# Memory cross-attention: softmax of three heads begun around the last query slot, the fourth head with its own root

## The chip, the cores and the metric

One core of one Trainium2 chip runs the whole program in one launch. The metric is device time in microseconds (us); lower is better. The kernel before was timed in three runs: 2620.62, 2627.58 and 2631.18 us, median 2627.58.

## The reference, cut to what matters

A first block (gated recurrence, long convolution, mixture of experts) is followed by two layers of a second block on 256 tokens of width 1024. Each layer is: FFN, a mixer, attention to a memory of 256 rows, FFN. The change is in the attention to the memory, four heads of 256 columns:

```
q = rms_norm(x) @ x_wq            # 256 x 1024, in four heads of 256
q = q * rsqrt(mean(q*q) + eps)    # over the 256 columns of a head; the gains lie in the keys
p = softmax(q @ k.T / 16)         # 256 x 256 a head; k and v were made earlier
x = x + concat(p @ v) @ x_wo
```

## The kernel before, in words

The five engines run programs of their own, each in the order written, and wait on counted semaphores. Weights come in slots of 1 MB: SP loads slot n into one of four ring buffers (L3088) when the slot four before it has been cut. Each slot is cut into a high and a low part (ACT copies the high part, L1543; DVE subtracts for the low part, through the helper at L2083), each into one of two buffers, and TensorE multiplies three products of high and low parts (`three`, L635, weights stationary; `three_rows`, L641, activations stationary). `cut_ahead(cutter, (x_q, i))` on ACT or DVE waits until slot x_q i has been multiplied and then cuts the slot two further on: for i = 2 output slot x_o 0, for i = 3 output slot x_o 1.

The stage of the change, once a layer, runs on TensorE so: four query slots, 48 matmuls each (`dense`), with the transposes of the row scales (`rs_row`, L683) between slots 1 and 2; the column sums of the squared queries, 8 one-column matmuls a head (L1486), with the scores of head 0 (L1474) ahead of the last head's; the scores of heads 1 to 3; per head the transposes of the probabilities (L1498); per head the attention (L1506); then the output projection in row pairs (L641). `dense` has a hook `middle`, called between its two halves of 24 matmuls.

Around it, DVE scales the queries out of PSUM (L2083), and ACT squares them (L2048). When all four heads' sums are there, ACT takes one root over eight columns (L2052); DVE inverts it and makes two scales (L2881 to L2884). Per head DVE reduces the maximum (L2899) and multiplies it by the scale, ACT makes the Exp (L2058), with row sums, and DVE divides (`divide`, L2889, L2893). ACT copies the turned probabilities to SBUF (L1532), DVE copies out the attended values (L2908).

The small PSUM banks are four, used in turn in the order that `small_plan` lists; `XB.claim` of an entry waits until the entry four before it has been read, by the engine that the plan names for it. So the order of the plan is also an order of waits. The keys and values are loaded by POOL's queue (L2920, semaphore kv_in).

```python
if g >= 4 and self.reader[g - 4]:
    pe.wait_ge(self.sems[self.reader[g - 4]], self.count[g - 4])
```

Of the kernel before, what the change touches and what calls it, by code (L numbers as in the profile page):

```python
# [19 lines left out]
ALU = mybir.AluOpType  # L20
# [15 lines left out]
LAYERS = 2  # L36
# [201 lines left out]
def small_plan():  # L238
# [42 lines left out]
    for l in range(LAYERS):  # L281
        seam(f"norm_ffn1{l}")
        for i in range(4):
            add("dve", "ffn1", l, i)
        seam(f"norm_mix{l}")
        add("act", "rs_row", f"norm_mix{l}")

        add("act", "kk_norm", l)
        for i in range(2):
            add("act", "lora", l, 0, i)  # L290
        for tt in range(TT):
            add("dve", "kk_tr", l, tt)
# [12 lines left out]
        add("act", "av_tr", l, 1)  # L305
        for step in range(8):
            if step < 6:
                add("dve", "score", l, step)
            if step > 1:
                add("act", "prob_tr", l, step - 2)  # L310
        for q in range(HP):
            add("act", "att", l, q)
        add("act", "pool", l)
        for tt in range(TT):
            add("dve", "att_share", l, tt)
        def turned(tt, names):
            for x in names:
                add("dve" if x == "b" else "act", "rw_tr", l, tt, x)

        turned(0, "abkv")  # L320
        for tt in range(TT):
            for x, r in (("A", "dve"), ("AT", "dve"), ("mean", "dve"), ("P2", "act"), ("P2T", "act"), ("BT", "dve"),
                         ("Q2", "dve"), ("P4", "act"), ("P4T", "act"), ("var", "act"), ("CT", "dve"), ("Q4", "dve"),
                         ("P8", "act"), ("DT", "dve"), ("Q8", "dve"), ("rs", "dve"), ("TR", "act"), ("X1", "act"),
                         ("BV", "act"), ("Q32", "dve"), ("bonus", "dve"), ("WU", "act")):
                if x in ("mean", "var", "rs"):
                    if tt:
                        add(r, x, l, 0)
                elif x != "bonus" or tt == 0:
                    for p in range(2):  # L330
                        add(r, x, l, tt, p)
            if tt == 0:
                turned(1, "a")
            for c in range(4 - tt):
                add("dve", "M", l, tt, c)
            add("dve", "R", l, tt)
            if tt == 0:
                turned(1, "bkv")
            add("act", "Y", l, tt)
        for x, r in (("mean", "dve"), ("var", "act"), ("rs", "dve")):  # L340
            add(r, x, l, 1)
        seam(f"norm_cross{l}")
        add("act", "rs_row", f"norm_cross{l}")
        add("act", "xnorm", l, "q", 0)
        for h in range(4):
            add("act", "xscore", l, h)
        for h in range(4):
            add("act", "xprob_tr", l, h)
        for h in range(4):
            add("dve", "xatt", l, h)  # L350
        seam(f"norm_ffn2{l}")
        for i in range(4):
            add("dve", "ffn2", l, i)
# [4 lines left out]
def program(nc, A, out):  # L358
    ctx = ExitStack()
    with ctx:  # L360
# [83 lines left out]
        XB = Banks(small_plan(), psx, x_read, [(which, l, 3) for l in range(LAYERS) for which in ("ffn1", "ffn2")])  # L444

        def slot_of(key):

# [169 lines left out]
        def _(pe):  # L617
# [456 lines left out]
            for l in range(LAYERS):  # L1074
# [381 lines left out]
                     between=early_turns(f"norm_cross{l}", "mix_rows"))  # L1456
                turn_piece(f"norm_cross{l}", "mix_rows", l, 2)

                for i in range(4):
                    if i == 0:  # L1460
                        dense((("x_q", l), 0), mn_cut, after_seam=f"norm_cross{l}",
                              last_turn=lambda: turn_piece(f"norm_cross{l}", "mix_rows", l, 3))
                    else:
                        dense((("x_q", l), i), mn_cut)
                    if i == 1:
                        rs_row(f"norm_cross{l}")
                b = XB.claim(pe, ("xnorm", l, "q", 0))

                def x_score(hd):

                    o = m2(XB.claim(pe, ("xscore", l, hd)))
                    for it in range(TT):
                        for c in range(2):
                            mm = pe.matmul(o[:, it, :], xq[:, 2 * hd + c, it * P:(it + 1) * P], xk[:, 2 * hd + c, :],  # L1474
                                           start=(c == 0), stop=(c == 1))
                    done(mm)

                for hd in range(4):
                    if hd == 3:
                        pe.wait_ge(S(f"kv_in{l}"), 80)  # L1480
                        x_score(0)
                    pe.wait_ge(S("x_sq"), 4 * l + hd + 1)
                    for it in range(TT):
                        j = 2 * hd + it
                        for c in range(2):
                            mm = pe.matmul(b[:, j:j + 1], sqq[:, 2 * hd + c, it * P:(it + 1) * P], ones[:, 0:1],  # L1486
                                           start=(c == 0), stop=(c == 1))
                    if hd == 2:
                        done(mm)
                mm.then_inc(S("x_normed"), 1)  # L1490
                for hd in range(1, 4):
                    x_score(hd)
                for hd in range(4):
                    pe.wait_ge(S("xprob"), 4 * l + hd + 1)
                    b = XB.claim(pe, ("xprob_tr", l, hd))
# [5 lines left out]
                for hd in range(4):  # L1501
                    b = m2(XB.claim(pe, ("xatt", l, hd)))
                    XB.was_read(pe, ("xprob_tr", l, hd))
                    for c in range(2):
                        for mt in range(2):
                            mm = pe.matmul(b[:, c, :], xv[:, mt, (2 * hd + c) * P:(2 * hd + c + 1) * P],  # L1506
                                           xpT[:, hd, mt, :], start=(mt == 0), stop=(mt == 1))
                    done(mm)

                def heads_cut(tt, k):  # L1510
                    if tt == 0 and k % 2 == 0:
# [15 lines left out]
        def _(act):  # L1527
# [360 lines left out]
            for l in range(LAYERS):  # L1888
# [164 lines left out]
                for hd in range(4):  # L2053
# [8 lines left out]
                for hd in range(4):  # L2062
                    b = x_ready(act, "xprob_tr", l, hd)
                    read(copy(xpT[:, hd, :, :], m2(b)))
                cut_acts(xo, mn_hi)
                cross_to_ffn(f"norm_ffn2{l}", l)
                ffn("ffn2", l)
# [7 lines left out]
        def _(dve):  # L2075
# [546 lines left out]
            for l in range(LAYERS):  # L2622
# [250 lines left out]
                    dread(tt_(piece(i), DB.bank(((part, l), i))[:, :], piece(i), ALU.add))  # L2873

                mix_to_cross(f"norm_cross{l}", lambda i: evict("mix_rows", "mix_out", i), l)
                for i in range(4):
                    b = m2(d_ready(dve, (("x_q", l), i)))
                    dread(tt_(xq[:, 2 * i:2 * i + 2, :], b, by_token, ALU.mult))
                    cut_ahead(cutter, (("x_q", l), i))
                XB.was_read(dve, ("xnorm", l, "q", 0))  # L2880
                dve.reciprocal(r16, r16)  # L2881
                dve.drain()
                dve.tensor_scalar(neg_r16, r16, -1.0 / 16, None, ALU.mult)
                dve.tensor_scalar(r16, r16, 1.0 / 16, None, ALU.mult)  # L2884

                def divide(hd):

# [8 lines left out]
                for hd in range(4):  # L2896
                    b = m2(x_ready(dve, "xscore", l, hd))
                    two = slice(2 * hd, 2 * hd + 2)
                    dve.tensor_reduce(tiny[:, 24 + 2 * hd:26 + 2 * hd], b, AXX, ALU.max)  # L2899
                    dve.drain()  # L2900
                    tt_(tiny[:, two], tiny[:, 24 + 2 * hd:26 + 2 * hd], neg_r16[:, two],
                        ALU.mult).then_inc(S("xscore_max"), 1)
# [274 lines left out]
```

## Time and profile before

| | |
|---|---|
| median of three runs | 2627.58 us |
| profiled execution, its own time | 2626.4 us |
| its span | 2624.6 us |
| PE busy | 2305.2 us, 88% |
| DVE busy | 1069.0 us, 41% |
| ACT busy | 857.3 us, 33% |
| mean granted clock of TensorE | 0.935 |
| stage of the change, layer 0 | 1750.08 to 1779.06 us |
| the same, layer 1 | 2379.68 to 2410.02 us |

The stage is taken from the end of query slot 2 to the first matmul of the output projection. Busy shares are means over the whole program, which has a long part bound by the loads of expert weights; for this change only the rows of the stage itself count. In an order of time, a row that begins later than the one above it ended shows what released it in brackets. The ends of matmuls are modelled, so starts are the better measure. PEclk is the granted share of TensorE's full speed.

### The profile page before, as it was taken

Reading aid. Unit: us, or ns where it says so; the run is one execution under the profiler, and the core shown is the slowest. Engines: PE = TensorE matmul, PEld = TensorE weight load, DVE = VectorE, ACT = ScalarE, POOL = GpSimd, SP = SyncE. Lnnn points to the kernel's source line nnn. Section 1 sums busy time; section 2 is a strip of 40 time slices with the busy share of each in tenths; the row PEclk is TensorE's granted clock in tenths of the full one; section 3 lists DMA queues with packets and bytes.
Section 4 is the critical chain, followed back from the end, with each engine's and each line's share of the span. In section 5 each row is a group of like instructions: output and inputs, shape, how many; then the busy total and the mean of one; then the engine's idle time right before and its main releaser. Section 6 shows DMA issues by size and latency. Waiting matters only on the chain.

```text
span 2624.6 us, 37287 instructions
## 1 busy us (share of the span) xinstructions
PE 2305.2 (88%) x15288; PEld 1641.8 (63%) x15288; DVE 1069.0 (41%) x1681; ACT 857.3 (33%) x1348; POOL 77.0 (3%) x87
## 2 busy tenths in 40 slices
PE   7998998677787777776779999899999999899999
PEld 7996593233333333222238888788888889778887
DVE  7767761000000000000025467565555547555544
ACT  4483140000010000000034455355445445445543
POOL 0000012000000000000000001000000000200000
PEclk9999999888887888889889999999999999899999
DMA  6434089999999999999986543144556554023553
GB/s 244 173 135 144 2 337 392 427 427 427 427 427 427 427 426 427 427 427 427 427 339 216 192 166 115 35 161 136 186 192 202 191 192 153 33 99 117 187 190 115
DMA packets 116818, 669.15 MB, mean 255 GB/s; under 512 B 10826, under 2 KB 14069, under 8 KB 56400
## 3 DMA queue, kind: packets, MB, share of 16 engines
q1 hardware_dynamic: 111376, 650.14, 63.7%
q0 software_dynamic: 3008, 12.96, 1.4%
q10 hardware_dynamic: 2304, 4.20, 0.4%
q8 instruction: 96, 1.57, 0.2%
q14 instruction: 34, 0.28, 0.0%
HBM read 662.01 MB, written 5.24 MB: 254 GB/s over the span
## 4 chain that ended last, share of the span: by engine, by line
PE 56%; DMA 25%; SPq 5%; DVE 5%; issue 3%; ACT 2%; DVEq 2%; POOLq 1%; ACTq 0%; POOL 0%
PE psd L641 22%; PE psd L635 10%; PE psx L641 9%; DMA scr<-in_w_up 8%; DMA ring<-in_w_down 7%; DMA hx<-in_w_down 6%; SPq L3032 5%; DMA e_w_hi<-in_w_up 2%; PE psd L1044 1%; DVE scr L2083 1%; PE psx L1059 1%; PE psd L1006 1%; PE psx L1300 1%; DMA ring<-in_w_gate 1%; PE psx L885 1%
## 5 line engine op out<-in xcount | busy, mean ns | idle before, releaser
L2083 DVE TENSOR_TENSOR w_lo<-ring,w_hi 128x1024 fp32r<-128x1024 f32 x436 | 515.8, 1221 | 392.2 <-ACT w_hi L1543 391.3
L1543 ACT ACTIVATE w_hi<-ring 128x1024 fp32r<-128x1024 f32 x436 | 437.0, 1048 | 474.8 <-PE psd L641 248.7
L641 PE MATMUL psd<-w_hi,h_cut 128*128 128x512 f32 x1536 | 481.4, 395 | 3.9 <-DVE h_cut L2083 3.5
L635 PE MATMUL psd<-h_cut,w_hi 128*128 128x256 f32 x1824 | 337.3, 287 | 12.1 <-DVE h_cut L2083 7.8
L641 PEld LDWEIGHTS psd<-w_hi,h_cut 128*128 128x128 f32 x1536 | 284.2, 188 | 61.5 <-DVE h_cut L2083 4.4
L641 PE MATMUL psd<-w_lo,h_cut 128*128 128x512 f32 x768 | 300.2, 391 | 0.0
L635 PEld LDWEIGHTS psd<-h_cut,w_hi 128*128 128x128 f32 x1824 | 288.0, 194 | 16.6 <-issue 13.9
L635 PE MATMUL psd<-h_cut,w_lo 128*128 128x256 f32 x912 | 260.1, 285 | 0.0
L641 PE MATMUL psx<-w_hi,halves 128*128 128x512 f32 x704 | 218.0, 391 | 0.0
L1532 ACT ACTIVATE scr<-psd 128x512 f32<-128x512 f32 x48 | 28.6, 596 | 566.3 <-PE psd L1022 359.4
L2083 DVE TENSOR_TENSOR scr<-psd,scr 128x512 f32<-128x512 f32 x20 | 13.8, 690 | 435.4 <-PE psd L1006 435.3
L1006 PE MATMUL psd<-scr 128*32 128x512 f32 x768 | 123.3, 750 | 66.2 <-DMA scr<-in_w_up 58.6
L635 PEld LDWEIGHTS psd<-h_cut,w_lo 128*128 128x128 f32 x912 | 177.1, 194 | 0.0
L641 PEld LDWEIGHTS psd<-w_lo,h_cut 128*128 128x128 f32 x768 | 144.5, 188 | 31.1
L641 PEld LDWEIGHTS psx<-w_hi,halves 128*128 128x128 f32 x704 | 131.2, 188 | 26.7
L1006 PE MATMUL psd<-ring,scr 128*32 128x512 f32 x512 | 88.7, 790 | 62.0 <-DMA ring<-in_w_up 42.5
L641 PE MATMUL psx<-w_lo,halves 128*128 128x512 f32 x352 | 137.1, 390 | 0.0
L2580 DVE COPY scr<-psd 128x512 f32<-128x512 f32 x16 | 11.1, 692 | 283.2 <-PE psd L1044 283.2
L1532 ACT ACTIVATE scr<-psx 128x192 f32<-128x192 f32 (+3 forms) x141 | 59.9, 433 | 178.6 <-PE psx L885 64.5
L1006 PEld LDWEIGHTS psd<-scr 128*32 128x32 f32 x768 | 19.9, 119 | 154.0 <-DMA scr<-in_w_up 125.1
L1006 PEld LDWEIGHTS psd<-ring,scr 128*32 128x32 f32 x512 | 12.5, 121 | 125.9 <-DMA ring<-in_w_up 85.1
L1833 ACT ACTIVATE scr<-psd 128x512 f32<-128x512 f32 x16 | 9.6, 597 | 232.2 <-PE psd L1006 232.2
(391 smaller groups left out, 2901.0 us busy)
## 6 DMA issues: line engine op xcount, KB each, us to landing
ring<-in_ffn_wi SPq DMA_DIRECT2D x88, 1024.0 KB, 5.3
scr<-in_w_gate SPq DMA_DIRECT2D x48, 1024.0 KB, 26.6
scr<-in_w_down SPq DMA_DIRECT2D x48, 1024.0 KB, 26.2
scr<-in_w_up SPq DMA_DIRECT2D x48, 1024.0 KB, 26.9
ring<-in_ffn_wo SPq DMA_DIRECT2D x44, 1024.0 KB, 4.9
ring<-in_w_gate SPq DMA_DIRECT2D x32, 1024.0 KB, 26.6
ring<-in_w_up SPq DMA_DIRECT2D x32, 1024.0 KB, 27.0
ring<-in_w_down SPq DMA_DIRECT2D x32, 1024.0 KB, 26.5
```

The lines of the kernel that those rows point to most:

```text
L635: mm = pe.matmul(o, w[u], a[:, v, :], start=start and i == 0, stop=stop and i == 2, **kw)
L641: mm = pe.matmul(o, a[:, u, :], w[v], start=start and i == 0, stop=stop and i == 2)
L885: mm = pe.matmul(b[:, :], fwd[:, tt, m * P:(m + 1) * P], taps_of[n][half][:, m // 2, tt, :], start=(tt == 0), stop=(tt == 1))
L1006: mm = pe.matmul(psd[t // 8][32 * j:32 * j + 32, :], xs[:, t % 8, :], e_ring[s % ERING][:, j * 512:(j + 1) * 512], start=(t % 8 == 0), sto ...
L1044: mm = pe.matmul(psd[2 + half][32 * j:32 * j + 32, :], actT[:, kt_ % 4, 32 * (kt_ // 4):32 * (kt_ // 4) + 32], down_rows(n)[:, j % 2, half ...
L1059: pe.matmul(acc[b][:, :], PT[:, tt * P:(tt + 1) * P], ye[:, half, :], start=False, stop=False, skip_group_check=True).then_inc(S("moe_sum" ...
L1300: mm = pe.matmul(tri(b, n)[r, q, :], MATS[lhs][p][r, q, :], rhs(p, q)[r, :], start=True, stop=True)
L1532: return act.activation(o, i, ACT.Copy)
L1543: act.activation(hi, src, ACT.Copy).then_inc(hi_cut, 1)
L2083: return dve.tensor_tensor(o, a, b, op)
L2580: dve.tensor_copy(ye[:, 1, :], psd[3][:, :]).then_inc(S("ye_ready"), 1)
L3032: sp.dma_start(dst, src).then_inc(e_land[s % ERING], 16)
```

## The change

The column sums, the root and the scales are split: heads 0 to 2 have one root, head 3 its own (`xnorm` entries 0 and 1, two steps of `x_normed` a layer). The sums of heads 0 and 1 and the scores of head 0 are placed ahead of query slot 3; the sums of head 2 and the scores of heads 1 and 2 between the halves of that slot. Behind it come the transposes of head 0, then the scores and sums of head 3, and the transposes of head 3 stand between the attention of heads 1 and 2. ACT and DVE get orders of their own to match: on both, the cut of output slot x_o 1 stands behind work of the first heads' softmax. The `xnorm` entries no longer count in the semaphore of finished small banks; they have `x_normed` alone. In the diff, a line in round brackets stands for unchanged instructions that are only moved into a helper.

```diff
@@ small_plan: order of the small PSUM banks
-        for h in range(4):
+        for h in range(3):
             add("act", "xscore", l, h)
-        for h in range(4):
+        add("act", "xprob_tr", l, 0)
+        add("act", "xnorm", l, "q", 1)
+        add("act", "xscore", l, 3)
+        for h in (1, 2):
             add("act", "xprob_tr", l, h)
-        for h in range(4):
+        for h in (0, 1):
+            add("dve", "xatt", l, h)
+        add("act", "xprob_tr", l, 3)
+        for h in (2, 3):
             add("dve", "xatt", l, h)
@@ TensorE
-                for i in range(4):
-                    if i == 0:
-                        dense((("x_q", l), 0), mn_cut, after_seam=f"norm_cross{l}",
-                              last_turn=lambda: turn_piece(f"norm_cross{l}", "mix_rows", l, 3))
-                    else:
-                        dense((("x_q", l), i), mn_cut)
-                    if i == 1:
-                        rs_row(f"norm_cross{l}")
-                b = XB.claim(pe, ("xnorm", l, "q", 0))
...
-                for hd in range(4):
-                    if hd == 3:
-                        pe.wait_ge(S(f"kv_in{l}"), 80)
-                        x_score(0)
-                    (column sums of head hd)
-                    if hd == 2:
-                        done(mm)
-                mm.then_inc(S("x_normed"), 1)
-                for hd in range(1, 4):
-                    x_score(hd)
-                (transposes of heads 0 to 3, then attention of heads 0 to 3)
+                def third_head():
+
+                    x_norm(XB.bank(("xnorm", l, "q", 0)), 2).then_inc(S("x_normed"), 1)
+                    x_score(1)
+                    x_score(2)
+
+                dense((("x_q", l), 0), mn_cut, after_seam=f"norm_cross{l}",
+                      last_turn=lambda: turn_piece(f"norm_cross{l}", "mix_rows", l, 3))
+                dense((("x_q", l), 1), mn_cut)
+                rs_row(f"norm_cross{l}")
+                dense((("x_q", l), 2), mn_cut)
+                b = XB.claim(pe, ("xnorm", l, "q", 0))
+                x_norm(b, 0)
+                x_norm(b, 1)
+                pe.wait_ge(S(f"kv_in{l}"), 80)
+                x_score(0)
+                dense((("x_q", l), 3), mn_cut, middle=third_head)
+                x_prob_back(0)
+                b = XB.claim(pe, ("xnorm", l, "q", 1))
+                x_score(3)
+                x_norm(b, 3).then_inc(S("x_normed"), 1)
+                x_prob_back(1)
+                x_prob_back(2)
+                x_attended(0)
+                x_attended(1)
+                x_prob_back(3)
+                x_attended(2)
+                x_attended(3)
@@ ACT
-                for i in range(4):
-                    cut_ahead(cutter, (("x_q", l), i))
-                    (square of query i)
-                b = XB.bank(("xnorm", l, "q", 0))
-                act.wait_ge(S("x_normed"), l + 1)
-                read(act.activation(r16, b[:, 0:8], ACT.Sqrt, bias=eps_col, scale=1.0 / 256))
-                (Exp of heads 0 to 3, copies of heads 0 to 3)
+                for i in range(3):
+                    cut_ahead(cutter, (("x_q", l), i))
+                    x_square(i)
+                act.wait_ge(S("x_normed"), 2 * l + 1)
+                b = XB.bank(("xnorm", l, "q", 0))
+                read(act.activation(r16[:, 0:6], b[:, 0:6], ACT.Sqrt, bias=eps_col, scale=1.0 / 256))
+                x_exp(0)
+                x_exp(1)
+                x_exp(2)
+                cut_ahead(cutter, (("x_q", l), 3))
+                x_square(3)
+                x_prob_kept(0)
+                act.wait_ge(S("x_normed"), 2 * l + 2)
+                b = XB.bank(("xnorm", l, "q", 1))
+                read(act.activation(r16[:, 6:8], b[:, 6:8], ACT.Sqrt, bias=eps_col, scale=1.0 / 256))
+                x_exp(3)
+                for hd in range(1, 4):
+                    x_prob_kept(hd)
@@ DVE
-                for i in range(4):
-                    (query i, cut_ahead of slot i)
-                (reciprocal and scales of all eight columns)
-                for hd in range(4):
-                    (reduce, drain, product of head hd)
-                    if hd:
-                        divide(hd - 1)
-                divide(3)
+                for i in range(3):
+                    x_query(i)
+                    cut_ahead(cutter, (("x_q", l), i))
+                x_top(0)
+                x_scales(slice(0, 6), 0)
+                x_max(0)
+                x_top(1)
+                dve.drain()
+                x_max(1)
+                x_top(2)
+                dve.drain()
+                x_max(2)
+                divide(0)
+                x_query(3)
+                x_top(3)
+                divide(1)
+                divide(2)
+                cut_ahead(cutter, (("x_q", l), 3))
+                x_scales(slice(6, 8), 1)
+                x_max(3)
+                divide(3)
```

The new helpers hold the instructions that stood in the loops: `x_norm` the eight one-column matmuls of a head, `x_score` its eight matmuls (now with a wait for DVE's scaled query of that head), `x_prob_back` the four transposes, `x_attended` the eight matmuls with the values, `x_square`, `x_exp`, `x_prob_kept` ACT's three steps, `x_query`, `x_top` (reduce), `x_max` (product with the scale) and `x_scales` DVE's.

## Rows read from the trace of the kernel before

**Rows 1.** stages by window: length, busy us and count by engine, PEclk, DMA, GB/s

```profile
1750.08:1755.85 5.77, 5.77 (x51) 5.77 (x50) 3.05 (x3) 2.53 (x3) 0.00 (x0) 1.00 0.68 201
...
1755.85:1779.06 23.21, 21.29 (x114) 18.36 (x113) 13.04 (x31) 12.88 (x28) 0.00 (x0) 0.93 0.25 86
...
1771.20:1774.45 3.25, 3.25 (x10) 2.50 (x8) 0.61 (x1) 0.25 (x1) 0.00 (x0) 0.50 0.00 0
...
2385.44:2410.02 24.58, 22.73 (x114) 19.82 (x113) 12.94 (x31) 12.88 (x28) 0.00 (x0) 0.86 0.24 81
...
2388.95:2395.75 6.80, 6.80 (x21) 5.76 (x21) 1.41 (x6) 2.75 (x6) 0.00 (x0) 0.50 0.50 157
```

**Rows 2.** TensorE in order of time, layer 0: start us, us, operation, [idle before]

```profile
1755.85 2.74 PE L1486 MATMUL psx<-con,scr 128*128 128x1 f32 x24
...
1758.44 1.97 PE L1474 MATMUL psx<-scr 128*128 128x256 f32 x8
...
1761.06 5.43 PE L1474 MATMUL psx<-scr 128*128 128x256 f32 x24
...
1766.33 1.28 PE L1498 MATMUL psx<-con,scr 128*128 128x128 f32 x8
...
1768.77 0.66 PE L1498 MATMUL psx<-con,scr 128*128 128x128 f32 x4 [1.16 <-DVEq L2894]
...
1770.16 0.66 PE L1498 MATMUL psx<-con,scr 128*128 128x128 f32 x4 [0.74 <-DVEq L2894]
...
1770.65 8.76 PE L1506 MATMUL psx<-scr 128*128 128x256 f32 x32
```

**Rows 3.** the same view, layer 1

```profile
2388.03 2.89 PE L1474 MATMUL psx<-scr 128*128 128x256 f32 x8
...
2403.30 7.07 PE L1506 MATMUL psx<-scr 128*128 128x256 f32 x32
```

**Rows 4.** POOL in order of time, layer 0

```profile
1705.18 3.65 POOL L2920 DMA_DIRECT2D scr<-kv  x5 [68.52 <-PE psd L1234]
```

**Rows 5.** ACT in order of time, layer 0

```profile
1756.05 2.00 ACT L1543 ACTIVATE w_hi<-ring 128x1024 fp32r<-128x1024 f32 x2 [3.23 <-PE psd L635]
...
1757.95 0.61 ACT L2048 ACTIVATE scr<-scr 128x512 f32<-128x512 f32 x1
...
1761.24 0.27 ACT L2052 ACTIVATE tiny<-psx,con 128x8 f32<-128x8 f32 x1 [2.67 <-PE psx L1486]
...
1761.53 1.28 ACT L2058 ACT_TABLE_LOAD   x1
...
1762.93 0.56 ACT L2058 ACTIVATE scr<-psx,tiny 128x256 f32<-128x256 f32 x1
...
1767.95 0.56 ACT L2058 ACTIVATE scr<-psx,tiny 128x256 f32<-128x256 f32 x1 [0.61 <-DVE tiny L2083]
...
1769.27 2.19 ACT L1532 ACTIVATE scr<-psx 128x512 f32<-128x512 f32 x4
...
1802.22 1.06 ACT L1543 ACTIVATE w_hi<-ring 128x1024 fp32r<-128x1024 f32 x1 [1.13 <-PE psd L641]
```

**Rows 6.** DVE in order of time, layer 0

```profile
1756.05 0.69 DVE L2083 TENSOR_TENSOR scr<-psd,rstd 128x512 f32<-128x512 f32 x1 [2.24 <-PE psd L635]
...
1757.20 2.36 DVE L2083 TENSOR_TENSOR w_lo<-ring,w_hi 128x1024 fp32r<-128x1024 f32 x2 [0.47 <-ACT w_hi L1543]
...
1761.54 0.20 DVE L2881 RECIPROCAL tiny<-tiny 128x8 f32<-128x8 f32 x1 [1.97 <-ACT tiny L2052]
...
1761.97 0.68 DVE L2899 TENSOR_REDUCE tiny<-psx 128x2 f32<-128x512 f32 x1
...
1766.99 0.69 DVE L2899 TENSOR_REDUCE tiny<-psx 128x2 f32<-128x512 f32 x1
...
1769.22 0.17 DVE L2889 RECIPROCAL tiny<-tiny 128x2 f32<-128x2 f32 x1 [0.53 <-ACTq L2061]
```

**Rows 7.** DMA issues of the page: KB each, median us to landing

```profile
ring<-in_ffn_wi SPq DMA_DIRECT2D x88, 1024.0 KB, 5.3
```

More of the change, by code:

```diff
@@ L443, in program @@
         DB = Banks(dense_plan(), psd, d_read)
-        XB = Banks(small_plan(), psx, x_read, [(which, l, 3) for l in range(LAYERS) for which in ("ffn1", "ffn2")])
+        XB = Banks(small_plan(), psx, x_read, [(which, l, 3) for l in range(LAYERS) for which in ("ffn1", "ffn2")]
+                   + [("xnorm", l, "q", n) for l in range(LAYERS) for n in range(2)])
         def slot_of(key):
@@ L1457, in _ @@
                 turn_piece(f"norm_cross{l}", "mix_rows", l, 2)
-                for i in range(4):
-                    if i == 0:
-                        dense((("x_q", l), 0), mn_cut, after_seam=f"norm_cross{l}",
-                              last_turn=lambda: turn_piece(f"norm_cross{l}", "mix_rows", l, 3))
-                    else:
-                        dense((("x_q", l), i), mn_cut)
-                    if i == 1:
-                        rs_row(f"norm_cross{l}")
-                b = XB.claim(pe, ("xnorm", l, "q", 0))
                 def x_score(hd):
                     o = m2(XB.claim(pe, ("xscore", l, hd)))
+                    DB.was_read(pe, (("x_q", l), hd))
                     for it in range(TT):
@@ L1476, in x_score, with x_norm @@
                     done(mm)
-                for hd in range(4):
-                    if hd == 3:
-                        pe.wait_ge(S(f"kv_in{l}"), 80)
-                        x_score(0)
+                def x_norm(b, hd):
                     pe.wait_ge(S("x_sq"), 4 * l + hd + 1)
@@ L1487, in _, with x_prob_back @@
                                            start=(c == 0), stop=(c == 1))
-                    if hd == 2:
-                        done(mm)
-                mm.then_inc(S("x_normed"), 1)
-                for hd in range(1, 4):
-                    x_score(hd)
-                for hd in range(4):
+                    return mm
+                def x_prob_back(hd):
+                    b = XB.claim(pe, ("xprob_tr", l, hd))
                     pe.wait_ge(S("xprob"), 4 * l + hd + 1)
-                    b = XB.claim(pe, ("xprob_tr", l, hd))
                     for mt in range(2):
@@ L1500, in _, with x_attended @@
                     done(mm)
-                for hd in range(4):
+                def x_attended(hd):
                     b = m2(XB.claim(pe, ("xatt", l, hd)))
@@ L2044, in _, with x_square @@
                 mix_to_cross(f"norm_cross{l}", l)
-                for i in range(4):
-                    cut_ahead(cutter, (("x_q", l), i))
+                def x_square(i):
                     DB.was_read(act, (("x_q", l), i))
@@ L2049, in _, with x_exp @@
                                    ACT.Square).then_inc(S("x_sq"), 1)
-                b = XB.bank(("xnorm", l, "q", 0))
-                act.wait_ge(S("x_normed"), l + 1)
-                read(act.activation(r16, b[:, 0:8], ACT.Sqrt, bias=eps_col, scale=1.0 / 256))
-                for hd in range(4):
+                def x_exp(hd):
                     act.wait_ge(S("xscore_max"), 4 * l + hd + 1)
@@ L2061, in _, with x_prob_kept @@
                     act.drain().then_inc(S("xscore_exp"), 1)
-                for hd in range(4):
-                    b = x_ready(act, "xprob_tr", l, hd)
-                    read(copy(xpT[:, hd, :, :], m2(b)))
+                def x_prob_kept(hd):
+                    read(copy(xpT[:, hd, :, :], m2(x_ready(act, "xprob_tr", l, hd))))
+                for i in range(3):
[16 more added lines that the diff above has]
+                    x_prob_kept(hd)
                 cut_acts(xo, mn_hi)
@@ L2875, in _, with x_query, x_scales, x_top @@
                 mix_to_cross(f"norm_cross{l}", lambda i: evict("mix_rows", "mix_out", i), l)
-                for i in range(4):
+                def x_query(i):
                     b = m2(d_ready(dve, (("x_q", l), i)))
                     dread(tt_(xq[:, 2 * i:2 * i + 2, :], b, by_token, ALU.mult))
[L2879 to L2884, printed above, removed]
+                def x_scales(cols, n):
+                    XB.was_read(dve, ("xnorm", l, "q", n))
+                    dve.reciprocal(r16[:, cols], r16[:, cols])
+                    dve.drain()
+                    dve.tensor_scalar(neg_r16[:, cols], r16[:, cols], -1.0 / 16, None, ALU.mult)
+                    dve.tensor_scalar(r16[:, cols], r16[:, cols], 1.0 / 16, None, ALU.mult)
+                    dve.drain()
+                def x_top(hd):
+                    b = m2(x_ready(dve, "xscore", l, hd))
+                    dve.tensor_reduce(tiny[:, 24 + 2 * hd:26 + 2 * hd], b, AXX, ALU.max)
+                def x_max(hd):
+                    two = slice(2 * hd, 2 * hd + 2)
+                    tt_(tiny[:, two], tiny[:, 24 + 2 * hd:26 + 2 * hd], neg_r16[:, two],
+                        ALU.mult).then_inc(S("xscore_max"), 1)
                 def divide(hd):
@@ L2894, in divide @@
                     dve.drain().then_inc(S("xprob"), 1)
[L2896 to L2902, printed above, removed]
-                    if hd:
-                        divide(hd - 1)
+                for i in range(3):
[5 more added lines that the diff above has]
+                x_top(1)
+                dve.drain()
+                x_max(1)
+                x_top(2)
+                dve.drain()
+                x_max(2)
[7 more added lines that the diff above has]
+                x_max(3)
                 divide(3)
```

## The prediction

> **What bounds the kernel now.** I read the stage windows first, then the order of time on TensorE, and last ACT and DVE where TensorE waits. The changed stage runs twice, once a layer: from the end of query slot 2 to the first matmul of the output projection, 1750.08 to 1779.06 and 2379.68 to 2410.02, together 59 us of a span of 2624.6. [rows 1] show what the reader is to see: TensorE is busy for 21.29 of the 23.21 us behind the last slot in layer 0 and for 22.73 of 24.58 in layer 1, so all that it waits for is 1.92 and 1.85 us. [rows 2] place this: 1.16 us before the transposes of the third head's probabilities, 0.74 before the fourth's, each released by DVE's division. The other loss is the clock. In [rows 1], 3.25 us of layer 0 and 6.80 us of layer 1 were granted 0.50, the lower of the two levels (1.2 of 2.4 GHz). At half speed these cost half their length, 1.63 and 3.40 us; in [rows 2, 3] the 32 attention matmuls take 8.41 us in layer 0 (1770.65 to 1779.06) and 6.72 in layer 1 (2403.30 to 2410.02), a difference of 1.69. So the whole that an overlap can win is 1.92 + 1.85 + 1.63 + 3.40 = 8.8 us, 0.34%.
>
> **The change, part by part.** No matmul, activation of data or DVE pass over data is added; TensorE's work is the same and moves. I lay the new order on the times of layer 0, with these durations: a column-sum matmul 0.108 us (24 in 2.59), a head's scores 1.76 (24 matmuls in 5.27), a head's four transposes 0.49 (1770.16 to 1770.65) [rows 2]; a head's attention at full clock 1.68 (6.72 / 4) [rows 3]; a query slot 5.77, so half of one 2.88 [rows 1].
>
> *Front part.* From 1750.08: 16 column sums 1.73, scores of head 0 1.76, half a slot 2.88, 8 sums 0.86, scores of heads 1 and 2 3.52, half a slot: slot 3 ends at 1763.72 instead of 1755.85. The new waits ahead of it I cost at nothing: the key and value loads were issued by 1708.8 [rows 4], over 40 us before; squares 0 to 2 are done while the slots run; the bank of head 2's scores was freed by the copy of the row scales. If a cover were missing, the price would be what one such wait shows, 0.74 to 1.16 us [rows 2]. Entering and leaving the slot a second time costs between nothing (the 8 sums and the scores followed each other without a gap) and some 0.1 us; I take nothing.
>
> *Softmax of heads 0 to 2.* The third head's sums end at 1757.31, the root starts 0.18 later and takes 0.27, the Exp table load 1.28 [rows 5], so Exp of head 0 starts at 1759.1 instead of 1762.9. Heads 1 and 2 follow their scores (1759.1 and 1760.8) by a reduce and a product, 0.96 from reduce to Exp [rows 6, 5]; Exp of head 2 ends near 1763.3. All of it lies beside slot 3. The division of head 0 is done at 1762.9, so its transposes run at once, 1763.72 to 1764.21.
>
> *What is late next.* DVE multiplies query 3 from 1763.92 (0.20 behind the slot, 0.69 long [rows 6]); TensorE's scores of head 3 wait for it until 1764.69: wait 0.48. They end at 1766.45. ACT cuts output slot 1 first (2.00 us [rows 5]) and then squares query 3 (0.61), to 1766.45; the sums run 1766.55 to 1767.41: wait 0.10. On DVE the reduce of head 3 stands ahead of the divisions of heads 1 and 2, so it blocks them until 1767.34; from a reciprocal to the transposes is 0.94 (1769.22 to 1770.16 [rows 6, 2]), so heads 1 and 2 are turned at 1768.36 and 1769.30: waits 0.95 and 0.45. Attention of head 0 ends at 1771.47. Behind its divisions DVE has the low cut of output slot 1, 2.36 us [rows 6], to 1771.66, and only then the scales of head 3: 0.43 from reciprocal to the end of the scales, 0.27 to Exp, so Exp at 1772.36 and its end at 1773.63 (1767.95 to 1769.22 is 1.27 [rows 5, 6]). ACT keeps head 1's turned probabilities only behind that Exp, 0.55 a head [rows 5]; and attention of head 1 needs both that copy and the bank of the fourth scores. It starts at 1774.25: wait 2.78. Then nothing is missing: transposes of head 3, attention 1 to 3, output projection at 1774.25 + 3 x 1.68 + 0.49 = 1779.78.
>
> So waits of 4.76 us stand where 1.92 stood, and the projection starts 0.72 us later than before in layer 0. The same 29.70 us behind 2379.68 give 2409.38 in layer 1, 0.64 earlier, since there 3.40 had been lost to the clock. Sum at full clock: +0.1 us.
>
> *Table loads.* The root of head 3 between two groups of Exp adds two table loads of 1.28 us a layer. They run from 1766.95, behind the copy of head 0: load, root and load end at 1769.8, and the root waits for the sums (1767.41) only while the load runs, as the load before Exp did (1761.53, while DVE had no scale ready) [rows 5]. DVE needs the root at 1771.7 and ACT the Exp table at 1772.3, so DVE's queue hides them with 2.4 us to spare. Without that cover they would cost at most their 2.56 us a layer. The Trainium skill (ScalarE: Activation LUTs, section What ACT_TABLE_LOAD costs) says to batch activations by table and gives a switch as 2.66 us, load and drain together. The trace shows the load alone, 1.28, and no such drain: the load began 0.02 us behind the root. By the page's price Exp of head 3 would start some 0.2 us later, the sum 0.4 us higher.
>
> *Queues.* ACT's cut of output slot 1 moves from 1756.05 to 1763.9, DVE's from 1757.20 to 1769.3. The projection needs it with its second slot, no earlier than 1779.78. SP's load into the ring slot that this cut frees goes out near 1771.7 and takes 5.3 us [rows 7]; its first user cuts at 1802.22 [rows 5]. POOL's loads don't move. These cost nothing; 25 us of cover would have to go first.
>
> *The clock.* The trace of before does not show what a stall of 2.78 us does. Its two nearest rows are the 3 us behind 1767.6 in layer 0, with waits of 1.16 and 0.74, after which the clock fell for 3.25 us, and the same waits in layer 1 (1.85), after which it did not. Below: no fall, nothing. Above: a stretch as long as layer 1's, 3.40 us a layer. I take 1.63 us a layer, layer 0's, since the new stall is longer than the one that brought a fall there. A second cause is in layer 1: there the clock fell at 2388.95 with TensorE busy without a gap, behind 24 one-column matmuls that end at 2388.03 [rows 1, 3]. The same 24 brought no fall in layer 0, and at most 16 stand together now, so ahead of slot 3 I expect none. The Trainium skill (TensorE: Matmul & The Clock Gate, Part 1) puts a fall down to an engine that stands idle. The trace agrees in layer 0 and not in layer 1. By that rule layer 1's 3.40 us would come back whatever is done to the waits, the sum would be +6.8, and splitting the sums would be worth nothing.
>
> Sum: 0.1 + 2 x 1.63 = +3.4 us. The profiled execution took 2626.4 us (span 2624.6 and 1.8 around it); it gives 2629.8, in round numbers 2630. The median of the three runs is 1.2 us above that execution, and they spread from 2620.62 to 2631.18.
>
> **The rivals.**
> - *No fall.* The stall comes, the clock holds in both layers: 2626.5 us. For it: layer 1 stood 1.85 us and held. Against it: layer 0.
> - *Faster: the overlap works whole.* DVE gets through the cut and the fourth scale while attention of head 0 runs, no wait is left and the clock never falls: 2626.4 - 8.8 = 2617.6. For it: the first three heads do come early. Against it: DVE's order, a reduce that waits for scores 3 and a 2.36 us cut, both ahead of the fourth scale, and ACT's copy of head 1 behind the fourth Exp.
> - *Slower: the clock falls long.* The 16 sums ahead of slot 3, or the stall, hold the clock down for 6.80 us a layer as in layer 1 before: 0.1 + 2 x 3.40 = +6.9, 2633.3. It decides from two such stretches a layer, 0.1 + 4 x 3.40 = +13.7, 2640.1, which alone would be past 0.5%. For it: the narrow sums brought one fall of two. Against it: at most 16 of them stand together now, and dense slots or scores follow at once.
> - *It does not do what it says.* All softmax waits for the third head's sums in the middle of slot 3, so ahead of the slot only one head's scores lie. If those sums were late too, Exp would start as before, and the fourth head's wait would come on top: the 4.76 us plus up to the old 1.9 a layer, 2633.6.
>
> **How the numbers follow.** Forecast 0.42, no fall 0.23, whole overlap 0.10, long falls 0.16, late sums 0.03, something that the trace does not show 0.06. A measurement of this kernel tells 0.5% (13.1 us) from no change; nearly every case lies inside it. Beyond it on the fast side nothing stands but the unknown, 0.02; on the slow side two long stretches a layer and the unknown, 0.04; same 0.94. The range reaches to just short of the whole overlap and over the long falls, with the spread of the runs: 2619 to 2639.
>
> **What would show it.** Right: Exp of head 0 some 3.8 us earlier behind slot 2's end than before; six table loads where two stood in the two stages (one Exp load each before, three loads each after); a wait near 2.8 us before the attention of head 1, released by ACT's copy; the output projection 29.7 us behind the end of slot 2, plus half of any stretch at 0.50. Wrong: no wait there, or one over 4 us; the projection less than 28 us behind; a wait inside slot 3; a change of the time outside the two stages of more than the runs' spread.

## The result: 0.17% slower, as forecast, with the waits where they were put and one of two losses to the clock missing

Over 20 runs each the median went from 2624.21 to 2629.30 us; the ratio is 1.0017, 95% interval 1.0010 to 1.0025, some 4.5 us. The forecast was 2630 us and +3.4 us. The profiled execution of the changed kernel took 2629.15 us, span 2627.3, so 2.7 us more than the profile of before. The two stages give 2.1 of these: 31.54 us behind slot 2 instead of 28.98 in layer 0, 29.85 instead of 30.34 in layer 1. The other 0.6 us lie outside the stages: 2565.9 us there, 2565.3 before. A second execution of the changed kernel (a2 below) took 2567.8 us there, so 0.6 us is within what executions differ by.

Stages of the changed kernel by window (columns as in [rows 1]): first from the end of slot 2 to the end of slot 3, then to the output projection, in both layers; behind each pair the stretch at half clock.

```profile
1749.61:1763.21 13.60, 13.60 (x98) 12.98 (x97) 6.74 (x15) 7.68 (x17) 0.00 (x0) 1.00 0.44 155
...
1763.21:1781.15 17.94, 13.57 (x67) 11.00 (x65) 9.64 (x22) 10.30 (x17) 0.00 (x0) 0.90 0.18 58
...
1774.10:1777.50 3.40, 3.40 (x9) 2.54 (x10) 0.69 (x1) 0.20 (x1) 0.00 (x0) 0.50 0.47 182
...
2382.91:2396.52 13.61, 13.61 (x99) 12.99 (x97) 6.73 (x15) 7.68 (x17) 0.00 (x0) 1.00 0.47 156
...
2396.52:2412.76 16.24, 13.54 (x67) 11.20 (x65) 9.64 (x22) 10.30 (x17) 0.00 (x0) 0.89 0.19 65
...
2402.15:2405.55 3.40, 3.38 (x10) 2.92 (x11) 2.83 (x6) 0.80 (x2) 0.00 (x0) 0.50 0.00 0
```

Up to the end of slot 3 TensorE has no gap, 13.60 us. Behind it, it is busy for 13.57 of 17.94 us in layer 0, so the waits are 4.37 us where [rows 1] had 1.92. Each layer has one stretch of 3.4 us at 0.50. In the kernel before it was one of 3.41 us in layer 0 and one of 6.82 in layer 1; the windows of [rows 1], 3.25 and 6.80, lie a little inside them:

```profile
1771.14:1774.55 3.41, 3.41 (x10) 2.66 (x9) 0.69 (x1) 0.31 (x1) 0.00 (x0) 0.50 0.00 0
```

TensorE of the changed kernel in order of time, layer 0:

```profile
1763.21 0.60 PE L1492 MATMUL psx<-con,scr 128*128 128x128 f32 x4
...
1764.25 1.96 PE L1472 MATMUL psx<-scr 128*128 128x256 f32 x8 [0.44 <-DVE scr L2126]
...
1767.89 0.63 PE L1492 MATMUL psx<-con,scr 128*128 128x128 f32 x4 [0.85 <-DVEq L2952]
...
1768.87 0.63 PE L1492 MATMUL psx<-con,scr 128*128 128x128 f32 x4 [0.35 <-DVEq L2952]
...
1769.33 1.89 PE L1502 MATMUL psx<-scr 128*128 128x256 f32 x8
...
1773.95 3.62 PE L1502 MATMUL psx<-scr 128*128 128x256 f32 x8 [2.73 <-ACT scr L1557]
...
1781.15 0.81 PE L648 MATMUL psd<-w_hi,halves 128*128 128x512 f32 x2
```

The two waits of [rows 2], 1.16 and 0.74 us, are gone; waits of 0.44, 0.85, 0.35 and 2.73 us stand instead, the last ahead of the attention of head 1 and released by ACT's copy. The same engine in layer 1:

```profile
2402.16 1.08 PE L1492 MATMUL psx<-con,scr 128*128 128x128 f32 x4 [0.35 <-DVEq L2952]
...
2403.04 3.14 PE L1502 MATMUL psx<-scr 128*128 128x256 f32 x8
...
2407.25 1.97 PE L1502 MATMUL psx<-scr 128*128 128x256 f32 x8 [1.07 <-ACT scr L1557]
...
2412.76 0.81 PE L648 MATMUL psd<-w_hi,halves 128*128 128x512 f32 x2
```

Here the clock fell already behind the short waits, at 2402.15: the attention of head 0 took 3.14 us, and the wait behind it shrank to 1.07. Head 1 began where it would have begun anyway, 24.34 us behind slot 2 in both layers.

ACT, layer 0: Exp of head 0, table load, root, table load, Exp of head 3, copies of heads 1 and 2.

```profile
1758.56 0.56 ACT L2082 ACTIVATE scr<-psx,tiny 128x256 f32<-128x256 f32 x1
...
1766.43 1.28 ACT L2104 ACT_TABLE_LOAD   x1
...
1767.73 0.26 ACT L2104 ACTIVATE tiny<-psx,con 128x2 f32<-128x2 f32 x1
...
1768.01 1.28 ACT L2082 ACT_TABLE_LOAD   x1
...
1771.90 0.56 ACT L2082 ACTIVATE scr<-psx,tiny 128x256 f32<-128x256 f32 x1 [2.61 <-DVE tiny L2126]
...
1773.21 1.09 ACT L1557 ACTIVATE scr<-psx 128x512 f32<-128x512 f32 x2
```

DVE, layer 0: the reduce of head 3, the cut of output slot 1, the reciprocal of the fourth scale.

```profile
1766.25 0.69 DVE L2936 TENSOR_REDUCE tiny<-psx 128x2 f32<-128x512 f32 x1 [2.15 <-PE psx L1472]
...
1768.88 2.36 DVE L2126 TENSOR_TENSOR w_lo<-ring,w_hi 128x1024 fp32r<-128x1024 f32 x2 [0.19 <-issue]
...
1771.15 0.16 DVE L2927 RECIPROCAL tiny<-tiny 128x2 f32<-128x2 f32 x1
```

The Exp table was there at 1769.29, and ACT then stood for 2.61 us, until DVE had come through the cut. Three table loads a layer (the first, for Exp of head 0, at 1757.27) stand where [rows 5] had one.

### The profile page after: what moved, and what is told of

Same layout as the page of the kernel before. It is cut to its first block, busy times and chain, and to the rows that moved or that the text cites. A ratio compares the mean times of both kernels' runs of the same rounds, so it can differ in the third digit from the quotient of the medians.

```text
span 2627.3 us, 37307 instructions
## 1 busy us (share of the span) xinstructions
PE 2309.2 (88%) x15288; PEld 1643.8 (63%) x15288; DVE 1069.3 (41%) x1687; ACT 862.1 (33%) x1354; POOL 77.1 (3%) x87
## 4 chain that ended last, share of the span: by engine, by line
PE 55%; DMA 26%; SPq 5%; DVE 5%; issue 3%; ACT 2%; DVEq 2%; POOLq 1%; ACTq 0%; POOL 0%
PE psd L648 22%; PE psd L642 10%; PE psx L648 9%; DMA scr<-in_w_up 8%; DMA ring<-in_w_down 7%; SPq L3101 5%; DMA hx<-in_w_down 5%; DMA ring<-in_w_gate 2%; DMA e_w_hi<-in_w_up 2%; DVE scr L2126 1%; PE psd L1051 1%; PE psx L1307 1%; PE psx L892 1%; DMA scr<-in_w_gate 1%; PE psd L1013 1%
```

## The experiments

There are two theories on what makes the long wait: *queue* (DVE's cut stands ahead of the fourth scale, and ACT's copy of head 1 behind the fourth Exp) and *table loads*. There are three on the clock: the *long wait* brings the fall, or the *short waits and narrow work* (the one-column matmuls) ahead of it do, or idle time alone does. Beside e1, e2, e4 and e5, with 12 runs each, the kernel before had a median of 2625.41 us over 35 runs. The others, a2, e3, e6 and e7, are one execution each, 2631.07, 2637.85, 2628.73 and 2630.02 us beside one of 2627.37 us of before; they are read for their stages. "Behind slot 2" counts from the end of query slot 2.

**The cut later (e1_cut_later).**

```diff
-                cut_ahead(cutter, (("x_q", l), 3))
                 x_scales(slice(6, 8), 1)
                 x_max(3)
+                cut_ahead(cutter, (("x_q", l), 3))
                 divide(3)
```

> The changed kernel with one edit: on DVE the low cut of output slot 1 (2.36 us) stands behind the fourth head's scales and product instead of ahead of them. Theory 'queue' (the fourth head's scale waits behind that cut, ACT's copy of head 1 behind the fourth Exp, and TensorE's attention of head 1 behind both): the Exp of head 3 starts 2.3 to 2.4 us earlier, as far as the table load allows (it ends 1.3 us behind the root), the wait before the attention of head 1 falls from 2.73 us to under 0.6, the output projection starts some 2.4 us sooner behind slot 2 in each layer, 4.8 us in all: about 2624.5 us, ratio to before 0.999 to 1.001. If the clock no longer falls either, up to 3.3 us more: 0.998. Rival 'table loads' (the two added loads of 1.28 us hold the fourth head): the Exp of head 3 does not move by more than 0.5 us, ratio stays at 1.0015 to 1.002. Rival 'clock only' (the wait costs little, the stretch at half clock is what is lost): the projection moves by less than 1 us unless the clock stays up.

Median 2622.62 us, ratio to before 0.9987 (0.9974 to 1.0000). The stages:

```profile
1753.36:1781.90 28.54, 26.91 (x162) 24.26 (x161) 16.31 (x37) 17.97 (x34) 0.00 (x0) 0.94 0.34 111
...
2380.22:2407.72 27.50, 25.48 (x162) 22.89 (x161) 16.31 (x37) 17.97 (x34) 0.00 (x0) 1.00 0.35 115
```

28.54 and 27.50 us, 5.35 us less than in the changed kernel. ACT around the fourth Exp, layer 0:

```profile
1771.76 1.28 ACT L2082 ACT_TABLE_LOAD   x1
...
1773.30 0.56 ACT L2082 ACTIVATE scr<-psx,tiny 128x256 f32<-128x256 f32 x1 [0.26 <-DVE tiny L2126]
```

The Exp starts 19.94 us behind slot 2 instead of 22.29, 2.35 sooner, and now stands only 0.26 us behind its table. TensorE in layer 1 waits 0.39 us for ACT's copy; in layer 0 the clock fell behind the short waits and hid even that:

```profile
2402.22 1.97 PE L1502 MATMUL psx<-scr 128*128 128x256 f32 x8 [0.39 <-ACT scr L1557]
```

Queue holds; table loads is out as the cause of the long wait, though the load now ends only 0.26 us ahead of the Exp. 3.4 us at half clock remain in layer 0 and none in layer 1.

**Twice the table loads (e4_loads_doubled).**

```diff
+                act.activation(tiny[:, 60:61], eps_col, ACT.Sqrt)
+                act.activation(tiny[:, 61:62], eps_col, ACT.Exp)
                 act.wait_ge(S("x_normed"), 2 * l + 2)
```

> The changed kernel with a small Sqrt and a small Exp (one column each, to unused columns) ahead of the fourth head's root on ACT, so that two more table loads of 1.28 us stand there in each layer, some 3.1 us in all. Theory 'queue': ACT's Exp of head 3 waited 2.61 us behind its table load for DVE, so the new work uses that up and the Exp starts only some 0.5 us later; +0.5 us a layer, ratio 1.0015 to 1.0025. Rival 'table loads': they lie on the path, +3.1 us a layer, +6.2 us, ratio 1.0035 to 1.0045.

Median 2628.58 us, ratio 1.0012 (1.0001 to 1.0024), beside 1.0017 for the changed kernel: no difference that can be told. ACT, layer 0, the fourth of the loads and the Exp:

```profile
1770.97 1.28 ACT L2082 ACT_TABLE_LOAD   x1
...
1772.26 0.56 ACT L2082 ACTIVATE scr<-psx,tiny 128x256 f32<-128x256 f32 x1
```

The Exp starts 22.70 us behind slot 2, 0.41 later than with two loads less: 3.0 us of new work on ACT went into the 2.61 us of waiting. What the loads also did was to delay the attention of head 0, whose bank is freed by the root, by 1.7 us; that ran into the same wait. The stages:

```profile
1749.56:1779.83 30.27, 27.08 (x163) 24.01 (x161) 16.37 (x37) 20.96 (x38) 0.00 (x0) 0.94 0.31 104
...
2379.07:2410.24 31.17, 28.09 (x163) 24.71 (x161) 16.38 (x37) 20.96 (x38) 0.00 (x0) 0.89 0.31 102
```

In layer 0 a stretch of 3.42 us at half clock began at 1770.65, ahead of the fourth Exp, and cost nothing: 30.27 us is the 29.85 of the changed kernel's layer 1 and the 0.41. In layer 1 the stretch was 6.83 us long, and 0.9 us of it was paid.

**The wait filled (e2_stall_filled).**

```diff
                 x_attended(0)
+                spare_bank = DB.bank((("x_rows", l), 0))
+                for n in range(12):
+                    pe.matmul(spare_bank[:, 0:256], ident, xk[:, n % 8, :], start=True, stop=True)
                 x_attended(1)
```

> The changed kernel with twelve more matmuls of 128x256 (0.22 us each, 2.6 us) that write a free PSUM bank and are read by nobody, between the attention of heads 0 and 1, where TensorE waits 2.73 us in layer 0. Theory 'idle': the fall of the clock behind that place comes from the idle time, so with the wait filled TensorE stays at 1.00 in layer 0, and the projection comes 1.6 us sooner there; in layer 1 the fall began ahead of the long wait, so less, 0 to 0.5 us. In all 1.6 to 2.1 us less than the changed kernel: 2627 us, ratio to before 1.0008 to 1.0014. Rival 'the clock falls whatever TensorE does there': the twelve run at half speed, 5.1 us, 2.4 us longer than the wait, and the kernel is 2.4 to 5 us slower than the changed one, ratio 1.0026 to 1.0036.

Median 2633.12 us, ratio 1.0029 (1.0016 to 1.0042). The number is the rival's, the mechanism is not: the edit was mis-sized. A `matmul` of the code on f32 operands is two matmul instructions of some 0.22 us, as the scores of one head (four in the code, eight in the trace) had shown, so 24 ran:

```profile
1768.32 3.37 PE L1502 MATMUL psx<-scr 128*128 128x256 f32 x8
...
1771.48 5.59 PE L1532 MATMUL psd<-scr,con 128*128 128x256 f32 x24
```

From 1771.48 to 1776.91 they took 5.43 us, the first half microsecond still at half clock; that is 2.7 more than the wait. And the clock had fallen ahead of the filling, in the attention of head 0, in both layers:

```profile
1768.40:1771.80 3.40, 3.40 (x10) 2.75 (x9) 2.30 (x6) 0.92 (x3) 0.00 (x0) 0.52 0.21 27
...
2403.45:2406.85 3.40, 3.40 (x10) 2.66 (x9) 2.03 (x6) 1.18 (x4) 0.00 (x0) 0.50 0.30 34
```

So it does not tell what the long wait does; it shows falls that the long wait did not bring. The stages took 33.75 and 33.74 us: with no wait left behind it, some 1.2 us of the slow stretch was paid here, on top of the 2.7 us.

**The changed kernel again (a2_changed_again).** No edit.

> The changed kernel unchanged, for two more looks at where the clock falls. Waits of 0.44, 0.85, 0.35 us again within 0.05; the wait ahead of the attention of head 1 is 2.73 where the clock falls behind it and 1.1 where it falls ahead of it; one stretch of about 3.4 us at half clock in each layer; stage length at full clock, half of that stretch taken off, 28.1 to 29.9 us.

```profile
1751.71:1783.24 31.53, 27.16 (x162) 24.12 (x161) 16.47 (x37) 17.99 (x34) 0.00 (x0) 0.95 0.31 100
...
2384.75:2414.60 29.85, 26.76 (x163) 23.60 (x161) 16.37 (x37) 17.98 (x34) 0.00 (x0) 0.94 0.31 106
```

31.53 and 29.85 us, as in the first execution to 0.01: in layer 0 the fall came behind the long wait of 2.73 and cost 1.7, in layer 1 ahead of it (wait 1.46 left) and cost nothing.

**The short waits filled (e7_short_waits_filled).**

```diff
+                spare_bank = DB.bank((("x_rows", l), 0))
+                for n in range(2):
+                    pe.matmul(spare_bank[:, 0:256], ident, xk[:, n, :], start=True, stop=True)
                 x_prob_back(1)
+                pe.matmul(spare_bank[:, 0:256], ident, xk[:, 2, :], start=True, stop=True)
                 x_prob_back(2)
```

> The changed kernel with matmuls of 128x256 that write a free PSUM bank and are read by nobody in its two short waits: two calls (four matmuls, 0.9 us) ahead of the transposes of head 1, one call (two, 0.45 us) ahead of those of head 2; the long wait ahead of the attention of head 1 stays. Theory 'long wait': the clock falls as in the changed kernel, no sooner than the long wait (some 20 us behind slot 2's end). Rival 'short waits and narrow work': it stays at 1.00 in both layers. The stage itself should be within 0.3 us of the changed kernel's where the clock does the same.

```profile
1750.76:1774.90 24.14, 21.16 (x140) 18.87 (x138) 12.93 (x32) 15.26 (x30) 0.00 (x0) 1.00 0.33 100
...
1775.30:1778.70 3.40, 3.40 (x10) 2.59 (x10) 0.67 (x1) 0.14 (x1) 0.00 (x0) 0.50 0.44 175
...
2383.70:2413.55 29.85, 26.68 (x168) 23.77 (x167) 16.37 (x37) 17.98 (x34) 0.00 (x0) 1.00 0.32 107
```

With the waits of 0.85 and 0.35 us filled, the clock held up to the long wait in both layers. Behind it, it fell in layer 0 (the stage 31.53 us again) and held in layer 1. Layer 1 took 29.85 us without any fall, exactly as long as the changed kernel with its fall ahead of the wait, so that fall cost nothing. Falls ahead of the long wait do come with the short waits there: in five of the eight stages of the changed kernel (both executions), e1 and e2. That filling them is what took the falls away is likely and not shown, with two stages. Both theories are half right.

**The long wait alone (e6_long_wait_alone).** The reordered kernel below, with DVE made late for the fourth division:

```diff
-                cut_ahead(cutter, (("x_q", l), 3))
                 x_scales(slice(6, 8), 1)
                 x_max(3)
+                cut_ahead(cutter, (("x_q", l), 3))
+                for n in range(2):
+                    dve.tensor_reduce(tiny[:, 60:62], xq[:, 6:8, :], AXX, ALU.max)
+                    dve.drain()
                 divide(3)
```

> The reordered kernel (waits of 0.44, 0.85, 0.35 and 2.73 us gone, one of 1.2 us left ahead of the transposes of head 3, clock at 1.00 throughout) with that one wait made longer: DVE's cut of output slot 1 behind the fourth product, and two reduces whose result nobody reads ahead of the fourth division, so that TensorE waits 2.7 to 3.2 us there, between attention work on both sides. Theory 'long wait': a single wait of this length brings the clock down behind it in at least one of two layers. Rival 'short waits and narrow work': the falls in the changed kernel come from the stretch of fourth sums and transposes with waits of 0.85 and 0.35, and the long wait alone brings none; 1.00 in both layers, and the projection is later than in the reordered kernel by the wait alone, 1.5 to 2.0 us.

```profile
1778.51 0.65 PE L1492 MATMUL psx<-con,scr 128*128 128x128 f32 x4 [3.00 <-DVEq L2953]
```

```profile
1778.97:1782.40 3.43, 3.43 (x11) 2.72 (x10) 1.56 (x3) 1.63 (x3) 0.00 (x0) 0.50 0.45 176
...
2407.05:2410.45 3.40, 3.40 (x11) 2.86 (x11) 1.89 (x3) 1.63 (x3) 0.00 (x0) 0.50 0.54 213
```

One wait of 3.00 us, and a fall at its end in both layers, none before it. The wait alone was enough in both. The stages took 29.8 us each, 3.5 and 3.3 more than in the reordered kernel: 1.8 of waiting, and most of the rest the clock.

**The sums twice (e3_sums_twice).** On the kernel before:

```diff
-                    for it in range(TT):
-                        j = 2 * hd + it
+                    for it in range(2 * TT):
+                        it, j = it % TT, 2 * hd + it % TT
```

> The kernel before with each head's eight one-column matmuls done twice (the second pass gives the same sums), so 48 stand in a row ahead of the scores of head 0 and 16 behind them; TensorE has 3.5 us more to do in each layer and no more waits. Theory 'narrow work': one-column matmuls bring the clock down although TensorE has no gap; with 48 in a row it falls at them or right behind them in both layers. Rival 'idle alone': the clock stays at 1.00 until the waits ahead of the transposes of heads 2 and 3, in both layers. One look, two stages.

One execution, 2637.85 us beside 2627.37 of before on the same chip. From the first sum on, in each layer up to the fall and then from the fall on:

```profile
1752.95:1757.20 4.25, 4.25 (x41) 4.25 (x39) 3.05 (x3) 2.52 (x3) 0.00 (x0) 0.98 0.55 217
...
1757.20:1770.55 13.35, 13.35 (x45) 11.75 (x46) 1.79 (x6) 2.75 (x6) 0.00 (x0) 0.50 0.25 79
...
2391.52:2395.40 3.88, 3.88 (x38) 3.88 (x36) 3.05 (x3) 2.52 (x3) 0.00 (x0) 0.99 0.61 243
...
2395.40:2402.10 6.70, 6.70 (x25) 5.98 (x25) 0.00 (x0) 0.00 (x0) 0.00 (x0) 0.50 0.48 157
```

TensorE is busy for every one of these microseconds, and the clock falls before the 48 one-column matmuls are through, in both layers, and stays down for 13.35 and 6.70 us. Idle alone is out: narrow work does it too. Around the waits of 1.03 and 0.74 us (layer 0) and 1.16 and 0.74 (layer 1) ahead of the transposes of heads 2 and 3, it fell a second time:

```profile
1777.51:1780.92 3.41, 3.41 (x11) 2.75 (x10) 0.00 (x0) 0.88 (x2) 0.00 (x0) 0.50 0.00 0
...
2412.39:2415.80 3.41, 3.07 (x10) 2.60 (x11) 0.25 (x1) 1.61 (x4) 0.00 (x0) 0.50 0.00 0
```

**Another order (e5_reordered).** The same work as in the changed kernel. DVE's part of the edit (on TensorE the transposes of head 1 move ahead of the fourth scores, on ACT the copy of head 1 ahead of the root, in the plan of the banks likewise):

```diff
                 divide(0)
+                divide(1)
                 x_query(3)
+                divide(2)
                 x_top(3)
-                divide(1)
-                divide(2)
                 cut_ahead(cutter, (("x_q", l), 3))
                 x_scales(slice(6, 8), 1)
```

> The changed kernel in another order, same work: the transposes of head 1 ahead of the fourth scores on TensorE; on DVE the division of head 1 ahead of the fourth query, that of head 2 ahead of the fourth reduce, and the cut of output slot 1 between that reduce and the fourth scales, where DVE waits for the root; on ACT the copy of head 1 ahead of the root. The banks follow the new order. Theory 'queue': the waits of 0.44, 0.85, 0.35 and 2.73 us go, one of about 1.3 us stays ahead of the transposes of head 3 (there the root and both table loads are the last), and the projection starts 26.3 us behind slot 2 if the clock stays up (after: 31.5 and 29.9; before: 29.0 and 30.3): 2 us below before at equal clock, 5 to 7 below with the clock up in both layers; 2618 to 2623 us, ratio 0.9975 to 0.9995. Rival 'clock only': a wait of 1.3 us brings the fall as the others did, 1.6 us a layer back: ratio 0.9995 to 1.0005. Rival 'table loads': the fourth head is no sooner than in the changed kernel, ratio over 1.001.

Median 2618.25 us, ratio to before 0.9976 (0.9963 to 0.9989): faster than before and than the change.

```profile
1747.68:1773.97 26.29, 25.11 (x162) 22.83 (x161) 16.27 (x37) 17.98 (x34) 0.00 (x0) 1.00 0.35 120
...
2375.22:2401.74 26.52, 25.14 (x163) 22.91 (x161) 16.27 (x37) 17.99 (x34) 0.00 (x0) 1.00 0.37 120
```

```profile
1765.45 3.62 PE L1502 MATMUL psx<-scr 128*128 128x256 f32 x16
...
1770.24 0.63 PE L1492 MATMUL psx<-con,scr 128*128 128x128 f32 x4 [1.18 <-DVEq L2953]
```

The projection starts 26.29 and 26.52 us behind slot 2 (26.3 expected), with waits of 1.18 and 1.38 us; 1.18 and 1.22 of them stand ahead of the transposes of head 3. The clock is at 1.00 throughout: one wait of 1.2 us between attention work brought no fall in two stages, and neither rival's ratio came. The two stages together are 6.5 us shorter than before and 8.6 shorter than with the change. Of the 6.5, some 5.1 are half of the 3.41 and 6.82 us that before spent at half clock; at equal clock the new order is worth 1.4 us.

The fourth Exp now starts 0.09 us (layer 0) and 0.30 us (layer 1) behind the end of its table load, so the table loads are next to set this wait:

```profile
2395.70 0.56 ACT L2082 ACTIVATE scr<-psx,tiny 128x256 f32<-128x256 f32 x1 [0.30 <-DVE tiny L2127]
```

## Why the prediction was right, and which term was not

Point by point, in times behind the end of slot 2 in layer 0, forecast against measured:

| step | forecast | measured |
|---|---|---|
| end of slot 3 | 13.64 | 13.60 |
| Exp of head 0 (12.85 before) | 9.0 | 8.95 |
| waits of TensorE | 0.48, 0.10, 0.95, 0.45, 2.78 | 0.44, 0, 0.85, 0.35, 2.73 |
| Exp of head 3 | 22.28 | 22.29 |
| projection, full clock | 29.70 | 29.85 (layer 1 of e7) |
| slack of the table loads on ACT | 2.4 | 2.61 |

*The front part and the new waits* came as laid out, each wait within 0.1 us. e1 and e4 show the cause of the long one: with the cut moved the fourth Exp came 2.35 us sooner, with the loads doubled only 0.41 later.

*Table loads.* The loads took 1.28 us each, with 0.02 us or less to the operation before them and, where that operation had its data, to the one behind (e4: a load of 1.28 us from 1770.97, the Exp at 1772.26). By what the Trainium skill gives for a switch (ScalarE: Activation LUTs, What ACT_TABLE_LOAD costs), 2.66 us with a drain, the fourth Exp would, as an estimate, have been 0.1 us later still. The trace does not agree: no such drain shows.

*The clock* is the term that was mis-sized. The step "I take 1.63 us a layer" said that the fall comes behind the long wait. It did in layer 0 (a stretch of 3.4 us, 1.7 us lost, the stage 31.54 where 31.33 was forecast). In layer 1 it came ahead of the long wait, in both executions, and the wait took it in: 29.85 instead of 31.33. So the stages gave +2.1 us where +3.4 stood. In these stages a slow stretch ahead of a wait for another engine was free as far as that wait was long; the one behind it was paid. Why the fall came ahead of the wait in one layer and behind it in the other stays open. That the stage loses nothing more ahead of slot 3 was right: sixteen narrow sums in a row brought no fall in any of the 16 stages of the changed kernel and its variants, while 24 did once in two and 48 twice in two. So the sum of +6.8, which stood on idle time alone bringing falls, did not come: the fall of layer 1 behind the narrow sums was not there again.

*The number.* That 2630 came within 0.7 us of the median is in part luck. The forecast was built on an execution of before that took 2626.4 us, 2.2 above the median of its 20 runs, and the stages lost 1.3 us less to the change than it had put down. The medians moved by 4.5 us (2.6 to 6.6 by the interval), the profiled executions by 2.7, which lies inside. How much before loses to the clock in its stages was seen in one execution only, so the 5.03 us priced as its loss, 3.40 of them in layer 1, may not be typical of it.

Of the rivals, *faster* failed where the prediction put it, on DVE's order; e5 shows that with this order mended, on TensorE and ACT too, the overlap is worth 6.5 of the 8.8 us it was priced at, most of it clock. *Slower by long falls* did not come: no stretch in the four stages of the changed kernel was over 3.4 us (e4 had one of 6.83). *Late sums* did not come either.

## What to carry to other kernels

When part of a chain is pulled ahead, look at what stands in front of its remaining part on every in-order queue: here one weight cut of 2.36 us that nobody needed for another 10 us, a reduce that waited ahead of ready divisions, and a copy queued behind an Exp that it did not need stood between a loss of 2.1 us in the two stages and a gain of 6.5. Lay the new order out by hand from the old trace first; durations from the same stage were good to some 0.1 us a step. Two table loads cost nothing where the engine would wait 2.61 us anyway, and a slow clock costs nothing ahead of such a wait; when the wait goes, both come near the path again (0.09 and 0.30 us of cover for the loads in e5; part of the slow stretch paid in e2).

## What the runs showed of the hardware that was not expected

The granted clock went to 0.50 among back-to-back one-column matmuls with no gap at all: in the two stages with 48 of them it stayed there for 13.35 and 6.70 us, scores of the same stretch included. A wait of 3.00 us was followed by a fall in two of two stages, and waits of 2.73 us in three of the four up to which the clock had held (layer 0 of both executions of the change and of e7; not layer 1 of e7). One wait of 1.2 us was followed by none in two stages (e5), but two waits of 1.0 to 1.2 and 0.7 us close together came with a fall in three of four (layer 0 of before and both layers of e3; not layer 1 of before). A `matmul` of the code on f32 operands, 256 columns wide, ran as two instructions of 0.22 us each.
